# A transformer layer on 8 cores: attention pieces dealt out with down products counted twice

### What does this kernel compute?

```python
h = h + 0.5 * swiglu_ffn(rms_norm(h, ffn1_norm), ffn1_w_gu, ffn1_w_down)
u = rms_norm(h, mix_norm)
qa, ka, va, qb, kb, vb = split(u @ w_in)              # QK-norm on q and k
ya = chunk_band_attention(qa, ka, va, 8, a_bias, None)     # 8 heads
yb = chunk_band_attention(qb, kb, vb, 2, b_alibi, sinks)   # 8 query, 2 KV heads
ga, gb = split(sigmoid(u @ w_gate))
h = h + (ga * (ya @ w_proj_a) + gb * (yb @ w_proj_b)) @ w_out
h = h + 0.5 * swiglu_ffn(rms_norm(h, ffn2_norm), ffn2_w_gu, ffn2_w_down)
h = h + sigmoid(rms_norm(h, ple_norm) @ w_ple_gate) * (p @ w_ple_proj)
```

### What does the change do?

Pieces are dealt out over the beats in proportion to a weight of each product, which was its number of matmuls. The weight of a down product becomes twice its number of matmuls; that of a gate or up product stays 8. The pieces, their order and the beats are the same.

```diff
     for _, _, T in WINDOWS[n]:
         nch = THIRDS[T][1] - THIRDS[T][0]
-        products += [8] * (4 * nch) + [nch] * 16
+        products += [8] * (4 * nch) + [2 * nch] * 16
     beats, done, k = [], 0, 0
     for x in products:
         done += x
         own = []
         while k < len(sums) and (k + 1) * sum(products) <= done * len(sums):
             own.append(k)
             k += 1
         beats.append(own)
```

### What did one profiled run look like?

One profiled execution on the slowest core, in us unless ns is written; L12 is line 12 of the kernel. 1 busy time (PEld: TensorE's weight loads), 2 busy tenths in 40 slices (PEclk: granted clock), 3 DMA queues, 4 the chain that ended last, 5 costly groups with the idle time before them and its releaser, 6 DMA issues.

```text
span 2823.5 us, 50700 instructions; the slowest of 8 cores (2818.6 to 2823.5 us)
## 1 busy us (share of the span) xinstructions
PE 2802.2 (99%) x14312; PEld 1265.9 (45%) x14312; DVE 1617.9 (57%) x2705; ACT 1363.2 (48%) x2201; POOL 660.6 (23%) x609
## 2 busy tenths in 40 slices
PE   9999999999999999999999999999999999999999
PEld 3444454444544444444445444444444444444444
DVE  4446656664465666565664545566565355637556
ACT  3122366642765563444447665254444667434344
POOL 0022210332031331422221032151231123222222
PEclk9999999999999999999999999999999999999999
DMA  9983873365286776445545112534553211225553
GB/s 207 247 166 105 190 206 113 115 147 135 58 193 155 173 171 169 153 142 172 167 157 185 63 66 68 192 115 136 179 175 109 76 61 58 71 75 179 168 179 116
DMA packets 109684, 396.00 MB, mean 140 GB/s; under 512 B 12656, under 2 KB 12656, under 8 KB 109168
## 3 DMA queue, kind: packets, MB, share of 16 engines
q1 hardware_dynamic: 83104, 297.33, 32.7%
q0 software_dynamic: 26320, 95.43, 17.2%
HBM read 346.58 MB, written 100.14 MB: 158 GB/s over the span
## 4 chain that ended last, share of the span: by engine, by line
PE 94%; DVE 1%; issue 1%; DMA 1%; ACT 1%; POOL 0%; SPq 0%; DVEq 0%; ACTq 0%; POOLq 0%
PE ps L1059 23%; PE ps L1085 15%; PE ps L1361 7%; PE ps L1277 6%; PE ps L1384 4%; PE ps L1369 3%; PE ps L1403 3%; PE ps L1218 3%; PE ps L1225 3%; PE ps L1237 3%; PE ps L1230 3%; PE ps L1242 2%; PE ps L1289 2%; PE ps L1202 2%; PE ps L1211 2%; PE ps L1303 2%
## 5 line engine op out<-in xcount | busy, mean ns | idle before, releaser
L1059 PE MATMUL ps<-sb_xn,sb_ring 128*128 128x512 bf16 x3008 | 677.0, 379 | 1.9 <-DVE sb_xn L1741 1.1
L1085 PE MATMUL ps<-sb_act,sb_ring 128*128 128x512 bf16 x1992 | 447.1, 379 | 0.0
L1059 PEld LDWEIGHTS ps<-sb_xn,sb_ring 128*128 128x128 bf16 x3008 | 282.2, 98 | 354.2 <-issue 32.9
L1969 DVE SCALAR_TENSOR_TENSOR sb_h<-ps,sb_h 128x512 f32<-128x512 f32 x384 | 262.2, 690 | 227.9 <-PE ps L1085 185.5
L1677 ACT ACTIVATE sb_P<-ps 128x1024 bf16<-128x1024 f32 (+1 forms) x208 | 207.4, 997 | 215.9 <-PE ps L1303 210.2
L1085 PEld LDWEIGHTS ps<-sb_act,sb_ring 128*128 128x128 bf16 x1992 | 189.0, 98 | 231.5 <-issue 10.8
L816 POOL TENSOR_TENSOR sb_rstd<-sb_rstd,sb_P 128x512 f32<-128x512 f32 x144 | 189.6, 1327 | 299.5 <-ACT sb_P L1460 296.9
L1361 PE MATMUL ps<-sb_xn,sb_ring 128*128 128x512 bf16 x1024 | 231.5, 379 | 0.0
L1277 PE MATMUL ps<-sb_xn,sb_ring 128*128 128x512 bf16 x832 | 195.9, 379 | 0.0
L1741 DVE SCALAR_TENSOR_TENSOR sb_xn<-sb_h,sb_gains,sb_rstd 128x512 bf16<-128x512 f32 x228 | 174.0, 789 | 28.7 <-ACT sb_rstd L1481 28.7
L2054 DVE SCALAR_TENSOR_TENSOR sb_tt<-sb_th,ps 128x512 f32<-128x512 f32 x128 | 87.7, 688 | 154.5 <-PE ps L1369 137.3
(11 more groups left out here) (168 smaller groups left out, 4347.6 us busy)
## 6 DMA issues: line engine op xcount, KB each, us to landing
sb_ring<-wb SPq DMA_DIRECT2D x403, 512.0 KB, 4.1
wb<-sb_ring SPq DMA_DIRECT2D x143, 512.0 KB, 6.7
sb_ring<-w POOLq DMA_DIRECT2D x99, 512.0 KB, 9.7
out<-sb_h POOLq DMA_DIRECT2D x24, 512.0 KB, 3.9
sb_h<-x SPq DMA_DIRECT2D x16, 512.0 KB, 16.8
sb_act<-wb POOLq DMA_DIRECT2D x16, 512.0 KB, 7.9
wb<-sb_act POOLq DMA_DIRECT2D x16, 512.0 KB, 3.9
sb_h<-x POOLq DMA_DIRECT2D x16, 512.0 KB, 7.7
```

The costliest lines, as they stand in the source:

```text
L1059: mm = pe.matmul(b, lhsT=r[:, e, k, :], rhs=xn[n % 2][:, k, slab(s)], start=(k == 0), stop=(k == 7))
L1085: mm = pe.matmul(b, lhsT=r[:, m % 2, c, :], rhs=act_b[:, 2 * c + s, :], start=(c == 0), stop=(c == nch - 1), skip_group_check=(d < ahead))
L1969: dve.scalar_tensor_tensor(out=h[n % 2][:, m, slab(s)], in0=ps[bank], scalar=0.25 if plain else 0.5, in1=h[n % 2][:, m, slab(s)], op0=ALU. ...
```

### What were the times without the change?

| | before |
|---|---|
| time, median of 3 runs (range) | 2825.69 us (2823.82 to 2826.0) |
| profiled execution: its time | 2824.72 us |
| its span on the slowest core | 2823.5 us |
| TensorE (PE) busy | 2802.2 us, 99% |
| VectorE (DVE) busy | 1617.9 us, 57% |
| ScalarE (ACT) busy | 1363.2 us, 48% |
| GpSimd (POOL) busy | 660.6 us, 23% |
| L1059, gate and up products | 677.0 us, x3008 |
| L1085, down products | 447.1 us, x1992 |

### Faster or slower?

About level: a run takes 0.28% more time than it did.

The changed kernel takes 2833.97 us (median of 11 executions, 2831.24 at best; before 2825.23 us beside it). The ratio is 1.0028, with a 95% interval of 1.002 to 1.0037: slower by about 8 us. The profiled execution took 2834.24 us.

What follows compares the result with a forecast made beforehand. The prediction took TensorE to bound the stretch, with no instruction added or removed and piece cost independent of place. Its terms summed to 0 on the path if the helpers keep up, giving 2825.5 us, range 2822.5 to 2830.

Steps and rivals of the forecast that it cites:

- TensorE bounds these windows and almost never waits there: Gate, up and down products with attention pieces between: TensorE has almost no gap, one 0.7 us wait in the attention's scores.
- The same work on TensorE, with the same switches, wherever a piece stands: Pieces between products: cost independent of place, 0.23 us a matmul, switch included, number of switches unchanged; sum 0.
- Gate and up products with fewer pieces between them give nothing, at most one wait of 0.7 us: Thinner gate and up products: nothing is waited for there, so no gain; at most the 0.7 us comes back.
- if the helpers keep up: Single down products between two pieces: the sum of 0 needs the helpers in time; judged narrow, but met.
- 0.36 us to spare: Down product starting at 2309.71: ScalarE's exponential ends at 2310.96, 0.36 us before the next scores would start at 2311.32.
- The strongest way to slower: Dense stretches: ScalarE queue uses up the 0.36 us, some 60 pieces wait about 0.2 us each; 12 us, 2837 us.

### Why was the prediction wrong?

The prediction was 2825.5 us, no change, in a range of 2822.5 to 2830; the kernel took 2833.97 us, 0.28% more. "Window" means here the run of FFN thirds between whose products the attention pieces of one pass stand; there are four, and the second has three thirds. Point by point:

- TensorE bounds these windows and almost never waits there: right. So any new wait goes straight into the time.
- The same work on TensorE, with the same switches, wherever a piece stands: right. Behind a single down product of seven matmuls the next scores begin 1.61 to 1.62 us after its start in both kernels, and sixteen down matmuls take 3.63 us in both.
- Gate and up products with fewer pieces between them give nothing, at most one wait of 0.7 us: right. That wait did go.
- The step that failed is that moving pieces costs nothing "if the helpers keep up", with the answer that they do. It was examined for ScalarE (0.36 us to spare) and VectorE, in the last window, where the DMA share is 0.2, against about 0.75 in the window of three thirds before the change. GpSimd, which adds the row sums of the attention, was left out. It also issues the weight casts (the transfers that fill the weight ring), and each can hold all that stands behind it in GpSimd's program until a write-back has landed. The main cause of the measured outcome is this: in the window of three thirds a row sum moved behind such a cast, which waited 4.9 to 10.1 us while DMA was full. TensorE then waited 1.3 to 3.5 us for the sum on six of the eight cores, and on four of them the clock fell to its lower level for some us behind the wait. That window grew by 3.7 us on the average core and by up to 6 us on the worst. With that window alone put back to the old dealing the kernel took 2829.07 us; with it alone dealt anew, 2830.64 us. With nothing but the casts moved behind the row sums, the window fell from 279.0 to 276.9 us and the slowest core's span from 2833.1 to 2827.7 us, while the same edit to the kernel before left its windows where they were.
- The strongest way to slower was named as squares and denominators queueing on ScalarE in dense stretches, 12 us in some 60 small waits. It was the wrong engine, and on the slow cores the wrong shape: on the slowest core one wait of 3.5 us stood beside waits of under 0.7 us in the windows. The four windows together had grown by 6.9 us on the average core. With the casts behind the row sums this fell by 3.2 us, to 3.7 us; and 0.8 of these 3.7 us are a wait for weights that only the later casts brought, so the order on GpSimd accounts for somewhat more than the 3.2 us. With GpSimd's adds of squares made short as well, so that VectorE's multiplies took 0.75 us again in place of 1.12 us, no window changed by over 0.3 us.
- Not foreseen either: the cores no longer end together. The metric is the slowest of eight. The average core lost 6.9 us in its windows, the slowest span rose by 9.6 us in the profiled execution. The same cast was held for 4.94 us on one core and 10.14 us on another, and the window of three thirds took 276.4 and 281.4 us on these two.
- The rest of the average loss, some 3 us (3.7 less the 0.8 for weights), stayed when GpSimd's order was changed, and its cause stays open. By the code, the places where a single down product stands between two pieces rose from 12 to 76. With down products counted one and a half times (41 places) and the casts behind the row sums, two windows lost at most 0.2 us and the two others 1.8 and 1.6 us, most of it in a single wait of 1.31 us for VectorE where gate and up products end and down products begin. So the margins there are met or missed place by place. Which places make up the 3 us is not shown.

In the first window a second effect stands beside the hold (core 2 of the changed kernel, VectorE, GpSimd, TensorE):

```profile
563.86 2.46 DVE L2027 TENSOR_TENSOR sb_P<-sb_P,sb_E 128x512 bf16<-128x512 bf16 x2
```

```profile
563.62 0.54 POOL L801 DMA_DIRECT2D sb_ring<-w  x1 [3.64 <-DMA wb<-sb_ring]
564.17 1.66 POOL L845 TENSOR_TENSOR sb_tt<-sb_tt,sb_P 128x768 f32<-128x768 f32 x1
```

```profile
566.58 0.41 PE L1323 MATMUL ps<-sb_P,sb_V 128*64 128x384 bf16 x4 [0.89 <-DVE sb_P L2027]
569.77 0.41 PE L1331 MATMUL ps<-sb_sq,sb_ones_bf 128*64 128x512 bf16 x2 [0.61 <-POOL sb_sq L845]
```

Held for 3.64 us, GpSimd began its add 0.3 us after VectorE had begun its two multiplies, and these took 2.46 us in place of 0.75 us. Together with the wait for the sum that is 1.5 us, and calling the casts behind the row sums gave back 1.0 us of this window on the average core. The Trainium skill, SBUF — State Buffer, section "SBUF: two separate sides", says that a VectorE operation with two SBUF inputs and a GpSimd operation that reads SBUF exclude one another for a whole instruction; the trace agrees, as 2.46 - 0.75 = 1.7 us is the length of the add, 1.66 us.

### What carries over to other kernels?

When work is dealt anew over a schedule that several in-order engines share, go through the program of every engine, the one that issues DMA too: what stands ahead of the moved work there, and how long may that wait? A hold of many microseconds can be harmless for as long as nothing urgent stands behind it, so look for the longest waits of the helpers in the profile before, also where nobody waits for them. Sample the margin where transfers are densest, not in the quietest window, and on a kernel that is timed by its slowest core price the worst core.

### What did the runs show of the hardware?

- The granted clock of a stretch fell below 1.00 behind TensorE waits of 2.23, 2.88, 3.02 and 3.54 us in one place, and not behind 1.31 and 2.40 us there. On core 0 it was 0.74 over 6.6 us, and 15 matmuls took 5.24 us where 16 take 3.63 us.
- The same cast waited for its write-back between 4.94 us (core 4) and 10.14 us (core 3) in one execution, with the DMA share at 1.03 and 1.05 on the two cores looked at. The cores, which had agreed within 0.4 us in that window, then differed by 5 us.
- GpSimd adds of 1.28 us, still running for 0.5 us after VectorE's pair of multiplies had begun, went with 1.12 us for the pair; with adds of 0.25 us that end before it, the pair took 0.75 us.
